# Products of constants with an unread result around the normalization sums of a two-layer diffusion backbone

**Trace summary.** How to read it: one execution, slowest core, us unless ns; L and a number is a source line. 1 busy time by engine, 2 the same in 40 slices (tenths; PEclk the granted TensorE clock), 3 DMA queues, 4 the chain that set the end, 5 groups by cost and what they waited for, 6 DMA issues and landing times.

```text
span 3311.0 us, 44353 instructions
## 1 busy us (share of the span) xinstructions
PE 3172.9 (96%) x18215; PEld 2864.7 (87%) x18215; DVE 1640.3 (50%) x2387; ACT 964.7 (29%) x1470; POOL 264.1 (8%) x316
## 2 busy tenths in 40 slices
PE   5999999999999999899999999999999998999999
PEld 4999999976669894489999999999999976678887
DVE  7754536434542736847634355432236547743333
ACT  4211212355441321233212122211212346632222
POOL 1100000200000006610000001000000100000000
PEclk8999999999999999999999999999999999999999
DMA  6533424411004220014423242322224120023332
GB/s 207 171 102 111 118 72 133 134 28 53 1 1 134 64 64 1 1 51 134 146 71 95 69 136 76 96 83 64 64 72 142 54 64 14 4 87 95 96 99 92
DMA packets 381726, 272.90 MB, mean 82 GB/s; under 512 B 17411, under 2 KB 357626, under 8 KB 381434
## 3 DMA queue, kind: packets, MB, share of 16 engines
q1 hardware_dynamic: 354576, 182.35, 19.0%
q0 software_dynamic: 25344, 88.09, 8.5%
q10 hardware_dynamic: 1641, 0.14, 0.0%
HBM read 262.16 MB, written 8.39 MB: 82 GB/s over the span
## 4 chain that ended last, share of the span: by engine, by line
PE 54%; ACT 2%; DVE 2%; issue 1%; POOL 0%; ACTq 0%; DVEq 0%
PE ps L464 48%; PE ps L1402 1%; ACT gpt L1441 1%; PE ps L1426 1%; PE ps L1384 1%; PE ps L1160 1%; DVE u_lo L612 1%; DVE hid_f L600 1%; ACT gp L1454 1%; PE ps L1841 0%; PE ps L1858 0%; PE ps L1842 0%; PE ps L1848 0%; PE ps L1875 0%; PE ps L698 0%
## 5 line engine op out<-in xcount | busy, mean ns | idle before, releaser
L464 PE MATMUL ps<-u_hi,w_hi 128*128 128x384 f32 (+2 forms) x2992 | 827.7, 346 | 24.3 <-DVE u_lo L612 19.1
L464 PE MATMUL ps<-u_lo,w_hi 128*128 128x384 f32 (+2 forms) x2992 | 820.7, 344 | 0.0
L464 PE MATMUL ps<-u_hi,w_lo 128*128 128x384 f32 (+2 forms) x2992 | 820.1, 343 | 0.0
L454 DVE TENSOR_TENSOR w_lo<-ring,w_hi 128x1024 fp32r<-128x1024 f32 (+3 forms) x357 | 413.4, 1159 | 788.1 <-ACT w_hi L439 593.8
L464 PEld LDWEIGHTS ps<-u_hi,w_hi 128*128 128x128 f32 x2992 | 539.4, 189 | 55.3 <-issue 27.7
L464 PEld LDWEIGHTS ps<-u_lo,w_hi 128*128 128x128 f32 x2992 | 541.6, 189 | 22.0 <-issue 1.7
L464 PEld LDWEIGHTS ps<-u_hi,w_lo 128*128 128x128 f32 x2992 | 541.1, 189 | 20.8
L439 ACT CAST w_hi<-ring 128x1024 fp32r<-128x1024 f32 (+3 forms) x229 | 221.6, 968 | 976.1 <-PE ps L464 940.2
L464 PE MATMUL ps<-hid_hi,w_hi 128*128 128x384 f32 (+1 forms) x1232 | 340.3, 345 | 0.0
L464 PE MATMUL ps<-hid_lo,w_hi 128*128 128x384 f32 (+1 forms) x1232 | 339.6, 345 | 0.0
L464 PE MATMUL ps<-hid_hi,w_lo 128*128 128x384 f32 (+1 forms) x1232 | 339.6, 345 | 0.0
(11 more groups left out here) (277 smaller groups left out, 3345.1 us busy)
## 6 DMA issues: line engine op xcount, KB each, us to landing
ring<-in_w_ff_in SPq DMA_DIRECT2D x176, 512.0 KB, 3.8
m_in<-in_w_mod POOLq DMA_DIRECT2D x128, 512.0 KB, 4.0
ring<-in_w_ff_out SPq DMA_DIRECT2D x64, 512.0 KB, 4.1
ring<-in_w_in_e SPq DMA_DIRECT2D x26, 512.0 KB, 3.9
ring<-in_w_ff_out SPq DMA_DIRECT2D x32, 384.0 KB, 3.5
m_first<-in_w_mod POOLq DMA_DIRECT2D x16, 512.0 KB, 13.9
ring<-in_w_out_e SPq DMA_DIRECT2D x16, 512.0 KB, 4.0
ring<-in_w_in_o SPq DMA_DIRECT2D x12, 512.0 KB, 3.8
```

What stands on the lines that cost most here:

```text
L454: dve.tensor_tensor(w_lo[:, b:b + WIDE[n]], ring[:, s:s + WIDE[n]], w_hi[:, b:b + WIDE[n]], ALU.subtract).then_inc(w_split_lo, 1)
L464: mm = pe.matmul(ps_at(p, c0, c1) if halved else pair(p)[:, c0:c1], w, x[:, c0:c1], start=start and i == 0, stop=stop and i == 2)
```

**Timings so far.**

| What | Value |
| --- | --- |
| Median of 3 executions | 3309.25 us |
| Lowest and highest | 3306.16 and 3309.8 us |
| Span of the profiled execution (it has no other time of its own) | 3311.0 us |
| TensorE busy with products | 3172.9 us, 96% |
| TensorE busy with weight loads | 2864.7 us, 87% |
| VectorE, ScalarE, GpSimd busy | 50%, 29%, 8% |
| Mean granted TensorE clock | 0.982 of full speed |
| TensorE's waits for u_lo before its products at L464 | 19.1 us, 9 times, the longest 5.5 |

**Reference program.**

```python
def rms_norm(t, gain=None):
    tf = t.astype(F32)
    y = (tf * lax.rsqrt(jnp.mean(tf * tf, axis=-1, keepdims=True) + EPS)).astype(t.dtype)
    return y if gain is None else y * gain

def modulate(t, shift, scale):
    return rms_norm(t) * (1 + scale) + shift

def swiglu(t, w_in, w_out):
    gate, up = jnp.split(t @ w_in, 2, axis=-1)
    return (jax.nn.silu(gate) * up) @ w_out

# in reference(), for layer l
h = h + 0.5 * m[:, 2] * swiglu(modulate(h, m[:, 0], m[:, 1]), w_ff1_in[l], w_ff1_out[l])
u = modulate(h, m[:, 3], m[:, 4])
...                                  # y = mixer(u, uc)
h = h + m[:, 5] * y
h = h + 0.5 * m[:, 8] * swiglu(modulate(h, m[:, 6], m[:, 7]), w_ff2_in[l], w_ff2_out[l])
```

**Change tried.** Two products of the matrix of ones with 512 columns of the table of constants go to bank 5 of PSUM ahead of the wait for acc, and four go to bank 0 behind the sums and behind the one-column products where there are any. Nothing reads either bank's result.

```diff
+        def pe_busy(pe, b, x, count):
+
+            for _ in range(count):
+                pe.matmul(bank(b), ones, x, start=True, stop=True)
+
         def pe_norm(pe, n):
             t = NORM_T[n]
             cs = [(c0, min(t, c0 + 512)) for c0 in range(0, t, 512)]
+            pe_busy(pe, 5, cst[:, 0:512], 2)
             pe.wait_ge(n_ac, 6 * n)
             for c0, c1 in cs:
                 pe.matmul(pair(3)[:, c0:c1], ones, acc[:, c0:c1], start=True, stop=False)
@@ -569,6 +575,7 @@
             if n in MODS_AT:
                 for slot_, job in enumerate(MODS[MODS_AT[n]]):
                     pe_mod_halves(pe, job, slot_, SEAM_BANKS[n])
+            pe_busy(pe, 0, cst[:, 0:512], 4)
```

**After the run.** The edit hardly moved the run time (+0.21%).

The kernel with the change took 3315.61 us, median of 18 executions (3309.85 to 3318.95), and the kernel before 3308.45 us in 18 executions (3306.03 to 3312.73). The ratio is 1.0021, with a 95% interval of 1.0014 to 1.0027: 7 us slower. A second set of executions gave 1.0022 (1.0011 to 1.0033).

The account below looks back on a forecast made before the run. The prediction took the VectorE and ScalarE chain at five seams, then TensorE's race against the u_lo blocks, as the bound. 4 us of delay plus 2 of blocking less 2 to 3 back made 3 us slower: 3312 us, between 3305 and 3319.

Parts of the forecast that it names:

- 4 us of delay: At all five seams, two products ahead of the sums make them and all behind 0.7 to 0.9 us later.
- 2 us of blocking: At the three seams with one-column products, four products hold TensorE past u_lo's arrival; begun at half clock, up to 1 us each.
- 2 to 3 us given back by the clock: At seams, less half-clock time: 1 us back at the last seam and 1 at the second, 2 to 3 in the sum.
- the one that the prediction gave for the third seam: Third seam: TensorE has caught up by 2082.66 and waits 0.48 us for u_lo again, so faster products would only wait longer.
- The rival that it named: Clock holds at all five seams, TensorE's backlog ends those stages: 10 us back against 4, 3303 us; no separate chance given.

**Why the prediction was right or wrong.**

The direction was right, the size less than half of the measured one. The forecast was 3312 us, 3 us slower than the kernel before, by 4 us of delay, 2 us of blocking and 2 to 3 us given back by the clock. Measured were 7 us, a ratio of 1.0021; the forecast gave 0.77 to a change within 0.2% and 0.15 to a slowdown beyond it, and the interval, 1.0014 to 1.0027, reaches to both sides of that mark.

The main cause: the products stand on TensorE's queue ahead of work that other engines or the next stage wait for. The two ahead of the sums delay the sums, and so the chain from sums over scale to u_lo; the four behind keep TensorE busy past the moment when u_lo is there. Together the five seams grew by 4.9 us in one profiled execution of the changed kernel and by 6.6 us in another: 2.4 us of delay, as with the two products ahead alone, and against that kernel 2.7 or 4.4 us of blocking and 0.1 us back (rounded). So the delay was sized 1.6 us too large, the blocking 0.7 to 2.4 too small, and the 2 to 3 us of the clock didn't come. That these errors in part cancel is luck, and it is why the forecast lies no further off.

- "Five delays of 0.7 to 0.9 us, 4 us": the mechanism held, the size was too large. The forecast took the recorded idle time ahead of the second sums, 0.86 us, from the 1.7 us of the two products. But the ends of products are modelled, and the slack is read from starts. At the last seam the second sums started 1.88 us behind the first ones in the kernel before and 0.86 behind them where nothing was waited for, in the changed kernel: 1.02 us of slack (and 2.40 less 1.29, 1.11, at the seams of 768 tokens). The sums came 0.69 and 0.60 us later, and were recorded 0.11 us shorter; the first block of u_lo came 0.58 us later at the last seam and 0.50 at the other four. With the two products alone the seams grew by 2.4 us. Four in their place cost 9.6 us more at the seams, and one, which takes 0.86 us and fits into the slack, cost nothing there.
- "Blocking at the three seams with one-column products, up to 1 us each, 2 us": this term was sized too small. It depends on where the clock falls. With 3.4 us at half clock the four products take some 5.4 us instead of 3.6, and the seam grows by 0.4 us; with 6.8 us the one-column products slow down as well, the first useful product comes 4.7 us after u_lo is there, and the seam grows by 2.0 us. With the four products behind the sums alone, one seam took 2.0 us more and two took 0.4; in the two profiles of the changed kernel it was one and two seams that had the 6.8 us.
- "2 to 3 us back by the clock": this step failed. Half-clock time at the seams fell from 30.7 us to 13.7 and 17.1, and it bought next to nothing: at the second and the last seam the clock held throughout in the changed kernel and was halved for 6.8 and 3.4 us in the one with the two products ahead alone, and the seams took 47.95 and 56.15 us against 47.98 and 56.25. With four products at the two seams that have no one-column products, and nothing else, the ratio was 0.9999 (0.999 to 1.0008). The reason is the one that the prediction gave for the third seam and then didn't use for the others: the u_lo blocks set the pace. At half clock TensorE falls behind them and catches up before the last one; at full clock it waits for them. In the records, the last interleaved product of the second seam's stage started 3.9 us behind the last u_lo, both with 6.8 us of half clock in the stage (kernel before) and without any (changed). In three others (four products behind the sums at all seams or at two, and one ahead alone) it was 4.3, with the half clock later behind the sums, so there TensorE hadn't quite caught up. With the delay taken off, that makes the second seam 47.45 to 47.88 us long in all the profiles, and the last one 55.57 to 55.89 wherever it had no more than 3.4 us of half clock. Faster products could thus give back at most 0.4 and 0.3 us at these two, and not 1 at each.
- The rival that it named, all clocks holding and TensorE's own backlog ending the stages, didn't occur: 13.7 to 17.1 us of half clock stayed at the seams, TensorE's waits for u_lo shrank from 19.1 to 8.1 us, and no stage began earlier for it.

The Trainium skill, in "TensorE: Matmul & The Clock Gate", section "HAM oscillation — how this bites in real kernels", takes half of the throttled time as the price of a cold clock. By that rule the half clock that went away at the seams, 13.6 us or more, would have given an estimated 6.8 us; the trace disagrees, with about 0.1 us at the two seams above. Outside the seams the executions lie nearer to it, with 9.4 us for 26.8 us of half clock, 0.35 of it.

What stays open: how much of the 7 us arises outside the seams, where the programs do the same, by half-clock time that the change moves there. The mean granted clock of all executions gives an estimate (what it lacks of full speed, doubled, is the share of half-clock time). It was 0.9853 in 18 executions and 0.9863 in 8 more of the changed kernel, and 0.9841 in 27 and 0.9844 in 17 of the kernel before: 8 to 12 us less of half-clock time in all, while the seams of the profiled executions had 13.6 and 17.0 us less. So 1 to 9 us more would lie outside, and at a third of a microsecond each they would make 0.4 to 3 of the 7 us. The kernel with two products ahead alone points the same way: its median is 5.4 us longer and its seams 2.4, at a mean clock of 0.9830. This takes the seams of all executions to be like those of the profiled ones, which isn't shown, and why half-clock time should move there stays open too.

**What to carry to other kernels.**

Before paying to keep a clock up, find what ends the stage that runs at the low clock: where it is another engine's chain, as the u_lo blocks here, a faster TensorE only waits longer. Filler work was free here where it was shorter than the idle time that it filled, at the clock that it got (0.86 us in 1.0 us of slack; 3.6 us ahead of u_lo at the two seams without one-column products), and it cost time wherever it was longer. It must not stand in the queue ahead of something that the chain waits for. Where executions spread by more than the effect, compare one stretch between two matching events, not the spans of two profiles.

**What the runs showed of the hardware.**

- TensorE's clock fell while the engine was recorded as busy all the time: behind 2 us with 36 one-column records, busy 2.00 of 2.00, the grant was 0.50 (third seam, kernel before). So the busy share alone didn't tell the clock.
- The same program gets its half-clock stretches in different places in each execution: outside the seams 64.8 to 91.6 us of them, and at the first seam of the changed kernel 3.4 us in one execution and 6.8 in the other.
